# The MLP's moving operand laid out in one row, and another starting pair of PSUM banks

**Profiler page.** The page is one execution under the profiler, slowest core; times in us unless marked ns, Lnnn a source line. Parts: engine busy times, 40 slices in busy tenths (PEclk is TensorE's granted clock), DMA queues, the critical chain, the costliest instruction groups (busy, mean ns, idle before and its releaser), DMA issues.

```text
span 1054.3 us, 20951 instructions
## 1 busy us (share of the span) xinstructions
PE 1019.6 (97%) x8768; PEld 880.7 (84%) x8768; DVE 767.6 (73%) x1071; ACT 544.2 (52%) x612; POOL 0.5 (0%) x7
## 2 busy tenths in 40 slices
PE   9999999999999999999999999989999979999998
PEld 7999999999866799989898787669976758888886
DVE  5999957678557669677787856758977667777643
ACT  5674544473354454445455333667687455455431
POOL 0000000000000000000000000000000000000000
PEclk8999999999999999999999999999999989999999
DMA  9454343244327664335353545866442337555441
GB/s 351 161 182 160 132 150 113 94 156 165 117 81 275 233 242 167 125 108 185 113 186 114 208 145 193 324 246 246 159 156 91 149 120 294 185 200 174 167 170 49
DMA packets 26300, 181.44 MB, mean 172 GB/s; under 512 B 3040, under 2 KB 3296, under 8 KB 4960
## 3 DMA queue, kind: packets, MB, share of 16 engines
q1 hardware_dynamic: 25056, 174.66, 45.3%
q10 hardware_dynamic: 1152, 5.45, 1.4%
HBM read 179.04 MB, written 1.05 MB: 171 GB/s over the span
## 4 chain that ended last, share of the span: by engine, by line
PE 87%; DVE 6%; ACT 3%; DMA 2%; issue 1%; SPq 0%; DVEq 0%; ACTq 0%
PE PS L923 84%; DMA RAW<-wst 2%; DVE WL L1824 2%; ACT WH L1405 1%; PE PS L1098 1%; DMA layer<-xt 1%; PE PS L1176 1%; PE PS L1326 0%; DVE X L2021 0%; DVE X L2020 0%; DVE layer_ln L2134 0%; DVE layer L2127 0%; ACT block L1709 0%; PE PS L1215 0%; DVE layer L2128 0%
## 5 line engine op out<-in xcount | busy, mean ns | idle before, releaser
L923 PE MATMUL PS<-XT,WH 128*128 128x256 f32 (+1 forms) x2432 | 514.4, 305 | 11.7 <-ACT MROW L1588 5.0
L923 PEld LDWEIGHTS PS<-XT,WH 128*128 128x128 f32 x2432 | 393.2, 192 | 36.7 <-ACT MROW L1588 5.9
L923 PE MATMUL PS<-XT,WL 128*128 128x256 f32 x1392 | 395.0, 284 | 0.0
L1824 DVE TENSOR_TENSOR WL<-RAW,WH 128x2048 fp32r<-128x2048 f32 x138 | 314.2, 2277 | 100.2 <-ACT WH L1405 96.8
L1405 ACT ACTIVATE WH<-RAW 128x2048 fp32r<-128x2048 f32 x138 | 262.7, 1904 | 211.9 <-PE PS L923 202.9
L923 PEld LDWEIGHTS PS<-XT,WL 128*128 128x128 f32 x1392 | 267.9, 192 | 0.0
L923 PE MATMUL PS<-WH,XT 128*128 128x512 f32 x320 | 104.5, 396 | 0.9 <-ACT MROW L1588 0.8
L923 PE MATMUL PS<-WH,YH 128*128 128x512 f32 x224 | 89.6, 400 | 1.1 <-DVE YL L2299 1.1
L923 PE MATMUL PS<-WH,YL 128*128 128x512 f32 x224 | 87.3, 390 | 0.0
L923 PE MATMUL PS<-WL,YH 128*128 128x512 f32 x224 | 87.3, 390 | 0.0
L923 PEld LDWEIGHTS PS<-WH,XT 128*128 128x128 f32 x320 | 60.1, 188 | 14.5 <-ACT MROW L1588 1.0
(11 more groups left out here) (289 smaller groups left out, 1031.1 us busy)
## 6 DMA issues: line engine op xcount, KB each, us to landing
RAW<-wst SPq DMA_DIRECT2D x162, 1024.0 KB, 4.9
LNW<-lnrow ACTq DMA_DIRECT2D x3, 1024.0 KB, 7.0
RAW<-wst SPq DMA_DIRECT2D x4, 512.0 KB, 5.0
layer<-xt SPq DMA_DIRECT2D x2, 512.0 KB, 5.6
XR<-x ACTq DMA_DIRECT2D x1, 1024.0 KB, 4.7
out<-X SPq DMA_DIRECT2D x4, 256.0 KB, 3.3
CST<-cst ACTq DMA_DIRECT2D x1, 640.0 KB, 8.4
PT<-pt SPq DMA_DIRECT2D x1, 512.0 KB, 5.6
```

What stands on the lines that cost most here:

```text
L923: return pe.matmul(o, lhsT, rhs, start=start, stop=stop)
L1824: tt(WL[:, i % RAW_RING, 0:n], RAW[:, i % RAW_RING, 0:n], as_float(WH[:, k % SPLIT_RING, 0:n]), ALU.subtract).then_inc(vector_done, 1)
```

**Old kernel.**

| | us |
|---|---|
| median of 3 runs | 1052.31 |
| lowest, highest | 1050.78, 1053.61 |
| the profiled execution's own time | 1056.31 |
| span of its trace | 1054.3 |
| busy: TensorE, VectorE, ScalarE | 1019.6, 767.6, 544.2 |
| mean granted clock of TensorE | 0.99 |
| first MLP product, first product of w_down | 860.87, 989.49 |

**Task.**

```python
mod = jax.nn.silu(c) @ w_ada[l] + b_ada[l]
sh1, sc1, g1, sh2, sc2, g2 = jnp.split(mod[:, None, :], 6, axis=-1)
...
hn = (_rms(x, norm2_g[l]) * (1 + sc2) + sh2).astype(x.dtype)
gate, up = jnp.split(hn @ w_gate_up[l], 2, axis=-1)
x = x + g2 * ((jax.nn.silu(gate) * up) @ w_down[l])
```

**Change tried.** XT gets the shape [P, KC, 2, T]: the high and the low part of a slice follow each other, so `features_wide` moves 512 columns that lie in one row. XTH and XTL stay views of it, now with gaps of one part between slices. Who writes several slices at once now writes strips of 256 columns, and names them so. XR0 stays at its address, which is now that of slices 4 to 7, high and low. The MLP's units take banks (0, 1), (2, 3), (4, 5), (6, 7) in this order, where they took (4, 5), (6, 7), (0, 1), (2, 3).

The claims become: ff 0 for xtl 5:0 and 5:1; ff 1 for xtl 5:2 and 5:3; ff 2 for the copies of rows 10 and 11; ff 3 for `adat` 10 and 11; from ff 4 on as before; down 0 for `ffa` 18, down 1 for `ffa` 19. The number of instructions and the three orders stay.

```diff
@@ -466,7 +466,7 @@
     quarters(5)
     ada(11)[0]()
     end_row()
-    wide = [(4, 5), (6, 7), (0, 1), (2, 3)]
+    wide = [(0, 1), (2, 3), (4, 5), (6, 7)]
     for j in range(FF):
         step("ff", j, on="TSV", banks=wide[j % 4], slab=(("ff", j),), readers="V", read_in=("ffa", j))
         step("ffc", j, on="S")
@@ -686,9 +686,9 @@
         WH = sb("WH", [P, SPLIT_RING, HALF], F32R)
         x_at = at[0]
         X = sb("X", [P, NT, D])
-        xtl_at = at[0] + 4 * KC * T
-        XT = sb("XT", [P, 2, KC, T], F32R)
-        XTH, XTL = XT[:, 0], XT[:, 1]
+        xr0_at = at[0] + 4 * KC * T
+        XT = sb("XT", [P, KC, 2, T], F32R)
+        XTH, XTL = XT[:, :, 0], XT[:, :, 1]
         y_at = at[0]
         YH = sb("YH", [P, 16, T], F32R)
         yl_at = at[0]
@@ -776,7 +776,7 @@
         U, XI = AX0.take(8, P), AX0.take(8, P)
         AL0 = Arena("layer0_ln", ln_at, 2 * D)
         BV, VN = AL0.take(8, P), AL0.take(8, P)
-        XR0 = place("XR0", xtl_at, [P, NT, D])[:]
+        XR0 = place("XR0", xr0_at, [P, NT, D])[:]
         OT = U.rearrange("p (h c) t -> p h (c t)", h=HG)
         SQO = PM.rearrange("p (h c) t -> p h (c t)", h=HG)
         RO = XI.rearrange("p (h c) t -> p h (c t)", h=HG)
@@ -978,8 +978,8 @@
                         ready(k // 2)
                     for a in range(2):
                         s, o = slice(a * P, (a + 1) * P), PS[:, step.banks[a], :]
-                        mm(o.rearrange("p (x t) -> p x t", x=2), wh[:, k, s], XT[:, :, k, :], start=k == 0, stop=False)
-                        last = mm(o[:, 0:T], wl[:, k, s], XT[:, 0, k, :], start=False, stop=k == KC - 1)
+                        mm(o, wh[:, k, s], flat(XT[:, k]), start=k == 0, stop=False)
+                        last = mm(o[:, 0:T], wl[:, k, s], XTH[:, k, :], start=False, stop=k == KC - 1)
                 return last
 
             def tokens(step, part, operand, blocks, ready=None):
@@ -1406,7 +1406,7 @@
 
             def s_xs(half):
                 act.wait_ge((x_loaded, rest_loaded)[half], 16)
-                fn(tiles(XTH, 4 * half, 4), tiles(XT0, 4 * half, 4), ACT.Copy).then_inc(scalar_done, 1)
+                fn(XTH[:, 4 * half:4 * half + 4], XT0[:, 4 * half:4 * half + 4], ACT.Copy).then_inc(scalar_done, 1)
                 if half:
                     act.dma_start(CST[:], cst_in).then_inc(cst_loaded, 16)
 
@@ -1559,7 +1559,7 @@
                         k, o = 2 * q + j, PS[:, b, j * T:(j + 1) * T]
                         last = fn(o, o, ACT.Identity, scale=MODG[:, i - 4, k:k + 1], bias=MODT[:, 2 * (i - 4), k:k + 1])
                     link(last)
-                fn(tiles(XTH, 2 * q, 2), PS[:, b, :], ACT.Copy).then_inc(scalar_done, 1)
+                fn(XTH[:, 2 * q:2 * q + 2], PS[:, b, :].rearrange("p (k t) -> p k t", k=2), ACT.Copy).then_inc(scalar_done, 1)
 
             def gate_half(name, layer, n, c):
                 act.wait_ge(vector_done, vector_at("lnb", layer, c, n))
@@ -1826,8 +1826,8 @@
 
             def v_xs(half):
                 dve.wait_ge(scalar_done, scalar_at("xs", half))
-                tt(tiles(XTL, 4 * half, 4), tiles(XT0, 4 * half, 4), as_float(tiles(XTH, 4 * half, 4)),
-                   ALU.subtract).then_inc(vector_done, 1)
+                k = slice(4 * half, 4 * half + 4)
+                tt(XTL[:, k], XT0[:, k], as_float(XTH[:, k]), ALU.subtract).then_inc(vector_done, 1)
 
             def split_y(src, t, n=1):
 
@@ -2041,8 +2041,8 @@
 
             def v_xtl(i, q):
                 dve.wait_ge(scalar_done, scalar_at("xt", i, q))
-                tt(tiles(XTL, 2 * q, 2), PS[:, bank_of("xt", i, q), :], as_float(tiles(XTH, 2 * q, 2)),
-                   ALU.subtract).then_inc(vector_done, 1)
+                k = slice(2 * q, 2 * q + 2)
+                tt(XTL[:, k], two(PS[:, bank_of("xt", i, q), :]), as_float(XTH[:, k]), ALU.subtract).then_inc(vector_done, 1)
 
             def add_gate(name, layer, n, c):
                 dve.wait_ge(scalar_done, scalar_at(*name))
```

**Outcome.** Change in run time: -0.52%.

| | before | changed |
|---|---|---|
| median of 4 runs | 1052.96 us | 1047.41 us |
| lowest, highest | 1050.78, 1054.88 | 1046.89, 1048.02 |
| profiled execution, its span | 1056.31, 1054.3 | 1047.35, 1045.3 |

The ratio is 0.9948, with a 95% interval from 0.9927 to 0.9969. In a second comparison (23 runs of before, 6 of the changed kernel) it was 0.9944 (0.9928 to 0.9961). So the change is faster, by 5.5 us of the 8.5 that were forecast. 1047.41 lies inside the stated range, 0.2 us under its upper end, and outside the bounds of the forecast itself (1042.3 to 1045.5).

The account below looks back on a forecast made before the run. It took TensorE, with work in 97% of the span, as the bound, plus stops before 870.70 us. Savings 2.9 + 2.3 + 1.0 + 2.4 = 8.6, less overlap 8.5, gave 1052.3 - 8.5 = 1043.8 us; range 1041.8 to 1047.6.

Parts of the forecast that it names:

- Edit 1: First MLP unit: with banks 0 and 1, ff 0 waits for VectorE's low parts, not MROW, and starts 2.9 us sooner.
- The clock: In ff 0: with idle time cut to 2.1 us, TensorE's clock stays high, worth 2.3 us.
- rival (a): At ff 0: the clock falls all the same, losing 2.3 us and giving 1046.1 us; chance 0.17.
- Edit 2: Second MLP unit: ff 1 waits for banks 2 and 3 instead of LNW, saving 1.0 us (0.9 to 1.1).
- Edit 3: At w_down's first products: the rest of the bank rotation removes a wait that cost nothing, so gain 0.
- Edit 4: In the MLP's 352 product pairs: 512 columns in one strip save 6.7 ns a pair, 2.4 us.
- rival (b): In the MLP's pairs: strips are free at the high clock, 353.5 ns has another cause; 1046.2 us, chance 0.12.
- Rival (d): In the narrow units: neighbouring high and low parts cost 6.7 ns a product, 20.9 us, giving 1064.7 us; chance 0.05.

Follow-up runs that it names:

- banks only: The kernel before with only the MLP's bank order changed, XT's layout as it was: median 1048.17 us, ratio 0.9951.
- first unit: The kernel before with banks 0 and 1 for ff 0 only, ff 1 keeping 6 and 7: median 1049.96 us, ratio 0.9969.
- the three kernels with stops: TensorE waits for ScalarE's copy before each later unit: old layout with new banks 1073.92 us, changed kernel 1075.25, old layout with both operand forms 1076.06.
- before with filled idle time: The kernel before with five products of ones into bank 7 in TensorE's idle time ahead of ff 0: median 1050.96 us, ratio 0.9973.
- Layout only: The kernel before with only XT's layout changed, the MLP's banks in their old order: median 1054.98 us, ratio 1.0016.
- four strips: The changed kernel with the 512 columns moved in four strips of 128, high and low in turn: median 1047.58 us, ratio 0.9945.
- the mixed kernel: Old layout, new banks, a stop ahead of each unit but the first; odd units move one strip, even units two: 1076.06 us (one run).
- the two changed kernels with filled idle time: The changed kernel with two products of ones ahead of ff 0: 1047.05 us, ratio 0.9932; with the kernel's start filled too: 1047.02 us, 0.9932.
- the kernel of stops with one strip: The changed kernel with TensorE waiting for ScalarE's copy of the previous unit before each unit but the first: 1075.25 us (one run).

**Why the prediction was right, and where it was not.**

**Edit 1, ff 0's banks: right.** Forecast 2.9 us, measured 4.99 - 2.08 = 2.91 in idle time, released by the instruction named. It is the largest part, and the wait of 2.07 or 2.08 us stands in every profile with the new first pair, but for the filled ones.

**The clock: the choice failed in the changed kernel's profiles.** I took it to stay at 1.00; it fell, later than before, and rival (a) came true. 0.7 of the 2.3 us came back, so 1.6 of the sum were missing there. In banks only, first unit and the three kernels with stops it stayed. The runs don't give the share of executions in which it falls. The price was right (before with filled idle time: 2.2 us in ff 0 by the trace).

**Edit 2, ff 1's banks: right, a little small.** Forecast 1.0, at most 1.1; from the ones product to ff 1 1.46 us less, of which 0.3 go back in ff 1's second product. Banks only against first unit: 1.8 us in the medians, which includes whatever the pitch gave.

**Edit 3: right, nothing.** The first product of w_down starts 0.35 us after the last high-weight product in the changed kernel and 0.36 in that before.

**Edit 4, the strips: wrong, although the number came true.** The failed step is the one that read 353.5 ns as two products plus a surcharge for the second strip. The pitch of one-strip products, 226.8 + 120.0 = 346.8, was a right sum for what a pair can take; the conclusion that two strips are what keeps it from that was not shown by any row. That strips are free, as in rival (b), is what the runs showed; that the pair took 347 ns in the changed kernel's units 1 to 21 all the same was luck. The other cause that (b) names, the change of bank at every second product, falls too: it stands in all these kernels, at both values. Layout only (one strip, long pitch), banks only and first unit (two strips, short pitch), four strips and the mixed kernel each speak against a price of strips.

The Trainium skill's rule in "TensorE: Matmul & The Clock Gate", section "Wait — 56ns, not 53.3ns?", has no term for strips. These runs agree in that point. In the same rule of the Trainium skill about 2.5 ns come on top of the columns at the high clock. These runs do not agree with it: 512 columns in one strip took 226.8 ns, 13.3 or more over the bare columns.

**The sum, and the luck in it.** Of the 8.5 us, edit 4's 2.4 and 1.6 of the clock's 2.3 did not come, which leaves 4.5. The medians have 5.5, with an interval of 3.3 to 7.7 us, so the two failed terms are enough to explain the shortfall. What came true in the changed kernel's profiles is rival (a) together with (b), to which I gave 0.04 and 1048.5 us, outside the stated range. That the measured 1047.41 lies inside it, by 0.2 us, is in part luck: part of the clock's price came back, but the forecast's mechanism did not hold for the strips, nor in these profiles for the clock.

**The base of the subtraction: a long execution.** The terms were worked out in a profiled execution of 1056.31 us, which stood 4.0 us above the median of its kernel, and their sum was taken from the median. In the profiles the difference is 9.0 us: 2.91 (stop) + 0.67 (ff 0) + 1.46 (stop) + 1.90 (pitch, less the 0.3) = 6.9 from ff 0 to w_down, and 2.0 ahead of it, where the change does nothing (the last modulation products start at 852.79 instead of 854.81). 1.3 us of that 2.0 stood from the first 29 us on: in before the clock was still low at 17 to 19 us, in the changed kernel no more (window of before, then of changed):

```profile
17.20:19.20 2.00, 2.00 (x11) 2.00 (x11) 1.03 (x1) 0.86 (x1) 0.00 (x0) 0.50 1.00 418
```

```profile
17.20:19.20 2.00, 2.00 (x19) 2.00 (x19) 1.22 (x1) 0.68 (x1) 0.00 (x0) 1.00 1.06 442
```

In the 23 runs of before on one chip the times went from 1050.79 to 1056.10 us, and those with the same mean clock of 0.993 from 1051.86 to 1055.51. So something beside the clock varies between executions, of the size of the pitch (118.79 - 116.56 = 2.2 us) and more. The runs say where it goes away. At a mean clock of 0.993, nine comparison runs of before spread over 3.7 us, and nine of first unit over 3.2 us (seven at 1049.28 to 1050.39, two at 1052.05 and 1052.43); in both kernels ff 1 waits for LNW. Nine runs of the changed kernel, banks only and four strips, in which it does not, lie within 1.1 us (1048.02 to 1049.16). So taking that stop away also took away the long executions. That these are the ones with the long pitch is argued, not shown: the only profiles of before and layout only had it, and the one of first unit, at 1048.34 us, had not.

**Rival (d), slower through the narrow units: fell.** The narrow products kept 120.0 ns in the changed kernel, and in layout only ff 0 started at 860.90 us, in before at 860.87.

**Open.** What sets the pitch. Within a stretch without a break and at one clock it never changed in these profiles; at a break it could go either way. Units 1 to 21, when they followed the ones product without a stop, always had the short one (changed twice, banks only, four strips, and the two changed kernels with filled idle time). After a stop there it was long in before (twice) and layout only, in which the clock had fallen in ff 0, and short in first unit and before filled, in which it had not. A fall of the clock isn't needed for a change: in first unit and before filled it went from long in ff 0 to short in ff 1 at a clock of 1.00 throughout, and in the changed kernel across the ones product alone. In the mixed kernel it changed across a stop with a fall and rise of the clock behind it. In the kernel of stops with one strip there was such a fall too and it stayed short. How a stream's start falls in time was not varied. Nor is it shown why layout only was slower than before by 0.03% to 0.30%. Its profile had a low clock for the first 5.9 us of ff 0, before 4.9, and the long pitch, as before. How many of its executions had either isn't known.

**What to carry to other kernels.**

Look at which bank a stage opens first, and who reads it last: a hand-over of two banks was worth all of the gain here and the form of the operand nothing, and the chain of waits named both stops. Before a small difference in pitch is put down to the form of an operand, find the same form with the other pitch; one profile can't tell a property of the instruction from a property of the execution. And when the profiled execution lies far above its kernel's median, don't take the sum of its savings from the median as it stands: part of them can be what made it long.

**What the runs showed of the hardware.**

The same stream of products (512 and 256 columns in turn) has two pitches at a granted clock of 1.00, 346.7 and 353.3 ns a pair, and keeps one through over 100 us without a break. It can change at a break: over a stop of 0.9 us (first unit, before filled) and over two products of ones with no stop (changed, twice). The strips of the moving operand (one, two 8 KB apart, four of 128 columns) make no difference. After 2.07 or 2.08 us of idle time the clock fell in three profiles (changed twice, four strips) and not in five (banks only, first unit, the three with stops). Writers with two or four strips cost what one run costs: 597 ns on ScalarE and 691 on VectorE for 512 columns.
